# Latent attention in a two-layer hybrid decoder: transposes and normalising one unit later, and a scaling moved from ScalarE to GpSimd

**Trace summary.** One profiled execution on the slowest core, in us unless ns is written; L12 is line 12 of the kernel. 1 busy time (PEld: TensorE's weight loads), 2 busy tenths in 40 slices (PEclk: granted clock), 3 DMA queues, 4 the chain that ended last, 5 costly groups with the idle time before them and its releaser, 6 DMA issues. The chain is left out here.

```text
span 949.9 us, 15423 instructions; the slowest of 8 cores (928.1 to 949.9 us)
## 1 busy us (share of the span) xinstructions
PE 847.2 (89%) x6161; PEld 698.5 (74%) x6161; DVE 533.3 (56%) x1184; ACT 424.3 (45%) x824; POOL 257.9 (27%) x180
## 2 busy tenths in 40 slices
PE   3999999778997797687867999999999999999995
PEld 3988876444564453344536999999999878999995
DVE  3544686468728758813361569999744265444401
ACT  4658137634534455346651465555443134322201
POOL 0268510055504100031011645555655100000000
PEclk9999997767786897899878899999999999999998
DMA  8554561022202200143205654444455599587660
GB/s 239 151 145 95 161 177 25 0 66 69 66 23 79 76 3 1 46 136 132 100 1 147 201 178 174 179 180 164 133 179 184 161 314 291 184 293 264 204 216 23
DMA packets 41520, 129.58 MB, mean 136 GB/s; under 512 B 7268, under 2 KB 21572, under 8 KB 34440
## 3 DMA queue, kind: packets, MB, share of 16 engines
q1 hardware_dynamic: 35560, 110.75, 37.3%
q0 software_dynamic: 5888, 17.83, 6.3%
HBM read 126.96 MB, written 1.09 MB: 135 GB/s over the span
## 5 line engine op out<-in xcount | busy, mean ns | idle before, releaser
L212 POOL TENSOR_TENSOR sb_trunk_weights_lo<-sb_stream_raw,sb_trunk_weights_hi 128x1024 fp32r<-128x1024 f32 (+2 forms) x46 | 115.5, 2512 | 113.9 <-ACT sb_trunk_weights_hi L196 57.0
L196 ACT CAST sb_trunk_weights_hi<-sb_stream_raw 128x2048 fp32r<-128x2048 f32 (+2 forms) x44 | 72.8, 1655 | 71.7 <-PE ps_bank L223 56.6
L357 POOL DMA_INDIRECT sb_stream_raw<-cache_T,sb_page_rows x64 | 68.8, 1074 | 128.5 <-PE ps_bank L1411 114.4
L223 PE MATMUL ps_bank<-sb_trunk_h_lo,sb_trunk_weights_hi 128*128 128x262 f32 x352 | 100.6, 286 | 0.0
L221 PE MATMUL ps_bank<-sb_trunk_h_hi,sb_trunk_weights_lo 128*128 128x262 f32 x352 | 100.4, 285 | 0.0
L222 PE MATMUL ps_bank<-sb_trunk_h_hi,sb_trunk_weights_hi 128*128 128x262 f32 x352 | 100.2, 285 | 0.0
L1931 DVE TENSOR_REDUCE sb_chunk_max<-ps_bank 128x1 f32<-128x512 f32 x64 | 42.0, 656 | 100.6 <-PE ps_bank L1528 97.3
L1528 PE MATMUL ps_bank<-sb_s_powers,sb_queries 97*128 97x512 f32 (+1 forms) x128 | 77.5, 703 | 0.5 <-ACT sb_u_tokens L1671 0.5
L212 DVE TENSOR_TENSOR sb_trunk_weights_lo<-sb_stream_raw,sb_trunk_weights_hi 128x1024 fp32r<-128x1024 f32 (+2 forms) x46 | 52.5, 1141 | 44.1 <-ACT sb_trunk_weights_hi L196 39.8
L1539 PEld LDWEIGHTS ps_bank<-sb_ident,sb_turn_area 128*128 128x128 f32 x176 | 22.8, 161 | 60.9 <-issue 58.4
L221 PEld LDWEIGHTS ps_bank<-sb_trunk_h_hi,sb_trunk_weights_lo 128*128 128x128 f32 x352 | 66.7, 189 | 0.1
(11 more groups left out here) (477 smaller groups left out, 2204.0 us busy)
## 6 DMA issues: line engine op xcount, KB each, us to landing
sb_stream_raw<-f_w_gu SPq DMA_DIRECT2D x28, 1024.0 KB, 4.9
sb_stream_more<-f_w_gu SPq DMA_DIRECT2D x16, 1024.0 KB, 5.6
sb_stream_raw<-f_w_down SPq DMA_DIRECT2D x22, 704.0 KB, 4.5
sb_stream_more<-f_w_down SPq DMA_DIRECT2D x10, 704.0 KB, 5.3
sb_stream_raw<-e_w_out SPq DMA_DIRECT2D x8, 768.0 KB, 6.3
sb_stream_raw<-o_w_in SPq DMA_DIRECT2D x6, 1024.0 KB, 7.9
sb_w_out_swa<-o_w_out SPq DMA_DIRECT2D x8, 512.0 KB, 12.5
sb_x_chunk<-x SPq DMA_DIRECT2D x6, 512.0 KB, 9.6
```

The costliest lines, as they stand in the source:

```text
L196: self.nc.scalar.copy(self.hi[:, n % self.RING, 0:width], self.stream.raw[:, n % SLOTS, 0:width]).then_inc(self.hi_done, 1)
L212: where.tensor_tensor(self.lo[n % self.RING][:, cols], self.stream.raw[:, n % SLOTS, cols], self.hi[:, n % self.RING, cols].bitcast(F32), ...
L223: return self.nc.tensor.matmul(out, hi, x_lo, start=False, stop=stop)
L357: nc.gpsimd.indirect_dma_start(out=ck[:, n % PR, :], out_offset=None, in_=A["cache_T"], in_offset=bass.IndirectOffsetOnAxis(ap=idx[:, n:n ...
```

**Starting point.**

| | us |
|---|---|
| time, median of 3 runs | 948.24 |
| profiled execution, its own time | 951.69 |
| its span, slowest core (core 7) | 949.9 |
| spans of all cores | 928.1 to 949.9 |
| PE / DVE / ACT / POOL busy over the span | 847.2 / 533.3 / 424.3 / 257.9 |
| busy in 250 to 310 us: PE / DVE / ACT / POOL | 53.64 / 36.57 / 27.00 / 20.59, PE clock 0.76 |
| busy in 310 to 370 us | 48.69 / 42.41 / 29.06 / 2.81, PE clock 0.90 |
| busy in 370 to 430 us | 47.54 / 32.89 / 29.44 / 9.49, PE clock 0.90 |
| busy in 430 to 490 us | 46.33 / 26.11 / 36.59 / 3.68, PE clock 0.90 |

**Task.**

```python
def mla_prompt_attn(q_nope, q_rope, ckv, k_rope, w_uk, w_uv):      # prompt: 1024 tokens, 16 heads
    k_nope = jnp.einsum('nsc,chd->nshd', ckv, w_uk)
    v = jnp.einsum('nsc,chd->nshd', ckv, w_uv)
...
        s = (jnp.einsum('nqhd,nshd->nhqs', qn_b, k_nope)
             + jnp.einsum('nqhr,nsr->nhqs', qr_b, k_rope)).astype(jnp.float32) * MLA_SCALE
        s = jnp.where(kpos[None, :] <= qpos[:, None], s, NEG)
        p = jax.nn.softmax(s, axis=-1).astype(v.dtype)
        return jnp.einsum('nhqs,nshd->nqhd', p, v)
...
def mla_sample_attn(q_nope, q_rope, ckv, k_rope, past_ckv, past_kr, w_uk, w_uv):   # one token a core, 8192 cached rows
    q_lat = jnp.einsum('nthd,chd->nthc', q_nope, w_uk)
    s_past = (jnp.einsum('nthc,nlc->nhtl', q_lat, past_ckv)
              + jnp.einsum('nthr,nlr->nhtl', q_rope, past_kr)).astype(jnp.float32) * MLA_SCALE
...
            if layer % 2 == 0:
                z = h @ e_w_in[li]
                y_s5, hr, hi = s5_mixer(u, h0_re, h0_im, ...)      # a complex diagonal scan over the tokens
                past_ckv = cache_mla_ckv[li][page_table].reshape(n, -1, MLA_KV_LORA)     # 64 pages a sample
                mix = jnp.concatenate([y_s5, o.astype(y_s5.dtype)], axis=-1) @ e_w_out[li]
            else:
                ...                                                # sliding-window attention with sinks
            x = x + mix
            f, new_buf = conv_ffn(rmsnorm(x, norm_ffn[layer]), ...)
```

**Patch.** Both chunks of a unit are turned two units after their scores, chunk 0 behind the scores of chunk 0 and chunk 1 behind those of chunk 1; ScalarE's copies out follow that order. `values` of a group's first pair of heads stands one unit later, and the tail of a group holds four turnings instead of three. VectorE normalises a unit after the second maximum of the next unit. GpSimd instead of ScalarE scales the first chunk's probabilities (128x512), and this operation stands between its gathers, behind those of the same unit. Numbers of operations, their sizes and the data moved are the same.

```diff
--- before.py
+++ after.py
@@ -1348,10 +1348,16 @@
                 nc.gpsimd.memset(qrz[:, :, :], 0.0).then_inc(cleared, 1)
                 pool.wait_ge(cleared, 1)
                 nc.gpsimd.memset(qaug[QK:ROWS, :, :], 1.0).then_inc(cleared, 1)
-                for n in range(PR, PAGES):
+                for n in range(PR, PR + 4):
                     gather_T(pool, n)
-                for t in range(STEPS):
-                    gather_rows(pool, t)
+                row_steps = {14: range(4), 22: range(4, 7), 23: range(7, 10), 24: range(10, 14), 25: range(14, STEPS)}
+                for U in range(2 * H):
+                    for n in range(PR + 4 + 4 * U, min(PR + 8 + 4 * U, PAGES)):
+                        gather_T(pool, n)
+                    for t in row_steps.get(U, ()):
+                        gather_rows(pool, t)
+                    pool.wait_ge(r_done, U + 1)
+                    nc.gpsimd.tensor_scalar(prob[2 * U % 4], prob[2 * U % 4], first[:, U % 4:U % 4 + 1], None, ALU.mult).then_inc(p0_done, 1)
 
             def attention_tensor(pe):
                 pe.wait_ge(s_half, 1)
@@ -1611,21 +1617,19 @@
                     U = 2 * HG * g
                     for u in range(2 * HG):
                         scores(U + u, 0)
+                        if u == 6:
+                            values(2 * g)
+                        if u >= 2:
+                            turned(U + u - 2, 0)
+                        scores(U + u, 1)
                         if u >= 2:
                             turned(U + u - 2, 1)
-                        scores(U + u, 1)
-                        if u == 5:
-                            values(2 * g)
-                        if u:
-                            turned(U + u - 1, 0)
                         for f in extra[g].get(u, ()):
                             f()
-                    for i, (q, c) in enumerate(((6, 1), (7, 0), (7, 1))):
+                    for i, (q, c) in enumerate(((6, 0), (6, 1), (7, 0), (7, 1))):
                         if g + 1 < NG:
                             keys(g + 1, i)
                         turned(U + q, c)
-                    if g + 1 < NG:
-                        keys(g + 1, 3)
                     values(2 * g + 1)
                     if g == 2:
                         page_values((6, 7, 8, 9))
@@ -1708,10 +1712,6 @@
                         nc.scalar.activation(shift[:, U % 4:U % 4 + 1], nms[:, k - 1:k], ACT.Exp, scale=-1.0, bias=nms[:, k:k + 1])
                     nc.scalar.activation(prob[C % 4][:, 0:n], bank[:, C % 2, 0:n], ACT.Exp, scale=MLA_SCALE, bias=nms[:, k:k + 1],
                                          accum_out=sums[:, k:k + 1]).then_inc(e_done, 1)
-
-                def scaled(U):
-                    act.wait_ge(r_done, U + 1)
-                    nc.scalar.activation(prob[2 * U % 4], prob[2 * U % 4], ACT.Copy, scale=first[:, U % 4:U % 4 + 1]).then_inc(p0_done, 1)
 
                 def turned_out(U, c):
                     C, n = 2 * U + c, width(U, c)
@@ -1766,25 +1766,22 @@
                 for g in range(NG):
                     U = 2 * HG * g
                     for u in range(2 * HG):
+                        exponential(U + u, 0)
                         for f in ahead[g].get(u, ()):
                             f()
-                        exponential(U + u, 0)
+                        if u >= 2:
+                            turned_out(U + u - 2, 0)
+                        exponential(U + u, 1)
                         if u >= 2:
                             turned_out(U + u - 2, 1)
-                        exponential(U + u, 1)
-                        if u:
-                            turned_out(U + u - 1, 0)
-                        scaled(U + u)
-                        if u == 5:
+                        if u == 6:
                             pair_out(2 * g)
-                    for i, (q, c) in enumerate(((6, 1), (7, 0), (7, 1))):
+                    for i, (q, c) in enumerate(((6, 0), (6, 1), (7, 0), (7, 1))):
                         if g + 1 < NG:
                             keys(g + 1, i)
                         turned_out(U + q, c)
-                        if g + 1 == NG and i < 2:
-                            parts.high_half(act, s_out0 + 1, i)
-                    if g + 1 < NG:
-                        keys(g + 1, 3)
+                        if g + 1 == NG and i in (1, 2):
+                            parts.high_half(act, s_out0 + 1, i - 1)
                     pair_out(2 * g + 1)
                     if g + 1 < NG:
                         values_of_keys(g + 1)
@@ -2080,9 +2077,11 @@
                         maximum(U + u, 1)
                         for f in between[3 * u + 1]:
                             f()
-                        normalise(U + u)
+                        if u:
+                            normalise(U + u - 1)
                         for f in between[3 * u + 2]:
                             f()
+                    normalise(U + 7)
                     for fs in between[24:27]:
                         for f in fs:
                             f()
```

**Forecast.** No engine is full in the attention; its ring of waits bounds it. Gains of 6 to 8 us (VectorE) and perhaps 2 (ScalarE), against 2 us for tails, gave about -7 us: 941 us, 8 times in 10 between 929 and 953.

**After the run.** The edit cost 4.0% of the run time.

| | before | after |
|---|---|---|
| time, median | 948.11 us | 983.37 us |
| profiled execution, span of the slowest core | 949.9 us | 979.7 us |
| PE / DVE / ACT / POOL busy | 847.2 / 533.3 / 424.3 / 257.9 us | 851.1 / 539.6 / 401.2 / 321.7 us |
| the attention's stretch, mean of 8 cores | 282.8 us | 315.6 us |
| last pair of heads copied out, slowest core | 503.8 us | 535.3 us |

The changed kernel is slower: the ratio of the times is 1.0404, with a 95% interval of 1.0308 to 1.0501. The stretch is from the start of the first unit's first maximum to the start of the last unit's first maximum (VectorE's TENSOR_REDUCE of `sb_chunk_max`), read from the timeline of each core. It grew by 32.8 us.

A forecast was written before the change was run, and what follows sets the result against it.

The forecast's parts named there:

- a gain in the waits of VectorE and ScalarE: Inside an attention unit: VectorE's 16.9 us wait for the second exponential and ScalarE's 9.7 us for the inverse both go.
- the ring of scores, maximum, exponential, copy and turning: In the attention: these steps precede the second turning through one bank, unchanged; TensorE waited 19.4 us in 12 such waits.
- 0.6 us a tail: In each tail: a fourth turning and copy cost TensorE about 0.6 us, four times, 2 us.
- the 16.9 us of the forecast: Inside a unit: VectorE stood 10.0 + 6.9 us for the second exponential before normalising; this wait goes.
- 6 to 8 us for VectorE and 2 for ScalarE: In the attention: gains expected from the waits inside a unit that go, the 2 us only perhaps.
- A third to a half of a wait: In the attention: the share of VectorE's 16.9 us wait counted as gain, some 6 to 8 us.
- 1.3 us for its multiplication: GpSimd's scaling, estimated from 2.5 us for 1024 columns; with four gathers 5.6 us in a unit of 6.3 to 7.
- The way to a slower end that it named: GpSimd's gathers or long scaling delay first turnings: 1 us in 20 units, 968 us; slower by over 2% had 0.06.
- The part behind the attention: The trunk after the attention: bound by TensorE, it would merely start earlier.
- ScalarE's scaling, 32 x 0.72 = 23 us: In the attention: this work leaves ScalarE, which mostly waited for a maximum afterwards, so little lies on the path.

**Why the prediction was wrong.**

The forecast was 941 us in 929 to 953, with a gain in the waits of VectorE and ScalarE; 983.37 us were measured, 4.0% slower than before.

**The main cause.** The turnings, moved a chunk's place later on TensorE, with the values and ScalarE's order that go with them, cost 22.8 of the 32.8 us by which the attention grew: with this order alone, scaling and normalising as before the change, the attention's stretch went from 282.8 to 305.6 us and the whole time up by 2.6% (2.1 to 3.0). The step that failed is the sentence that the change leaves the ring of scores, maximum, exponential, copy and turning as it is. It does not, in three ways:

- ScalarE's side work (the sample's exponential, gelu, the gates) came to stand between the exponential and the copy that TensorE's next turning waits for. Moved alone in the kernel before it cost 9.9 us of the stretch; moved back in the kernel with the later turnings it gave 9.1 us. In the diff this is one pair of lines that change places, and the prediction did not price them.
- The values of a group's first pair of heads now stand between the scores and the turning that the next exponential needs. In the unit read ScalarE stood 6.91 us for that turning, where it had stood 2.32 us for its maximum. With the side work moved back, the four pairs of units around the values took 4.8 us longer in all. No run moves the values alone.
- The tails hold a fourth turning, and no key product stands any more between the last turning and the values. The prediction had 0.6 us a tail for this, less what falls away in unit 1, 2 us in all. With the whole change the three tails between the groups took 16.0 us longer, with the later order alone 7.9, and with the side work out of the way 5.3 (0.8, 1.9 and 2.6).

With the side work moved back, the later turnings still cost 13.7 us: 5.3 in the tails, 4.8 around the values, 3.6 in two units whose side work ScalarE does ahead of its exponential again. Putting a key product back between a tail's last turning and the values gave 2.5 us, and up to six buffers for probabilities instead of four 2.1, both at the edge of what the stretch can tell. The rest no run takes away, and its cause stays open. TensorE's waits ahead of turnings and values together grew by 3.0 us only in that kernel; half of the 13.7 us, 6.9, is TensorE being busy longer at a granted clock of 0.85 instead of 0.87. Over the whole change this is 14.6 of the 32.8 us (0.83 instead of 0.87). The kernel before shows the clock's price by itself: its two cores at 0.83 were 9.4 us longer in the attention than the six at 0.88 or 0.89. The prediction has no term for it. That the later turnings bring the lower clock about is likely, as it came with every kernel that has them and not with the side work alone, but no run separates the two.

**The gain that was forecast.** The waits did go: VectorE's wait for the second exponential ahead of its normalising fell from 19.9 us to 1.0 over the whole attention (the 16.9 us of the forecast are those from 250 to 490 us). Little came of it, as VectorE waited for the next scores instead: its idle time ahead of the maxima rose from 100.6 to 135.0 us. With the scaling on ScalarE, normalising and scaling a unit later made the attention 2.1 us shorter than the later turnings alone (303.5 against 305.6 us). The forecast counted 6 to 8 us for VectorE and 2 for ScalarE. A third to a half of a wait is no count of what it is worth; here most of it became the next wait.

**GpSimd.** The prediction took 1.3 us for its multiplication; it measured 1.95 on average, and ScalarE's had been 0.72. The way to a slower end that it named, a first turning that comes late for GpSimd and holds up the next exponential, is there: TensorE waited 37.8 us for GpSimd in 15 waits. It is the second cause, not the first. Giving the scaling back to ScalarE took 12.1 us off the stretch, and adding GpSimd and the later normalising to the later turnings brought 10.0. Normalising early and leaving the scaling on GpSimd cut the wait for it to 7.1 us, but the stretch by 1.9 only: TensorE's waits for ScalarE's copies rose from 28.1 to 50.1 us in its place.

**What held.** The part behind the attention took 446.1 us before and 444.4 after: it merely started later. ScalarE's scaling, 32 x 0.72 = 23 us, left ScalarE (busy time 424.3 to 401.2 us), and little of it was on the path.

From the kernel before to the change in three steps, the later turnings with the side work in its old place cost 13.7 us, the side work 9.1, and GpSimd with the later normalising 10.0. They add up to 32.8 us because each is the step from one kernel to the next, so the sum is no check on them. Taken away from the whole change one at a time, the side work gave 7.2 us and GpSimd's scaling 12.1.

The Trainium skill, "Perfetto Trace Analysis", section Optimization Strategy, says that the same gap repeating on the engine that should be saturated can mean too few buffers. TensorE, the busiest engine here, has such a gap ahead of its turnings. With up to six probability buffers for four it shrank by 1.1 us only (41.1 to 40.0 us in the stretch, mean of 8 cores), and the stretch by 2.1, so these buffers are not what it lacked; a second bank for the turnings was not tried.

**What to carry to other kernels.**

When an in-order engine's list is changed, write down for each wait what now stands between its producer and its consumer on every engine, side work included; a pair of lines that change places can cost as much as a slow operation. A long matmul group that comes to stand between scores and the turning that another engine needs can hold that engine up while all sizes stay the same. Idle time ahead of one operation can be idle time that stood ahead of another, as here with turnings and values, so count all of an engine's idle time, and its busy time and granted clock beside it. And a wait that goes is worth nothing until the next one in the same ring is known: here VectorE's waits for ScalarE turned into waits for TensorE.

**What the runs showed of the hardware that was not expected.**

GpSimd's multiplication of 128x512 by a column took one of three durations in 29 of 32 cases (1.58, 1.66 to 1.74, 2.17 to 2.26 us), and in those read it went by what VectorE ran beside it. Timeline of GpSimd in the changed kernel:

```profile
308.03 1.58 POOL L1360 TENSOR_SCALAR sb_turn_area<-sb_turn_area,sb_unit_first 128x512 f32<-128x512 f32 x1
...
325.06 2.19 POOL L1360 TENSOR_SCALAR sb_turn_area<-sb_turn_area,sb_unit_first 128x512 f32<-128x512 f32 x1 [4.80 <-DVE sb_unit_first L1941]
331.67 1.73 POOL L1360 TENSOR_SCALAR sb_turn_area<-sb_turn_area,sb_unit_first 128x512 f32<-128x512 f32 x1 [4.41 <-DVE sb_unit_first L1941]
```

and of VectorE, beside that of 325.06:

```profile
325.21 0.69 DVE L1917 TENSOR_TENSOR sb_s_work<-sb_s_work 128x520 f32<-128x520 f32 x1
325.82 1.10 DVE L1794 TENSOR_TENSOR sb_s_work<-sb_s_work 128x520 f32<-128x520 f32 x1
```

That of 308.03 ran beside VectorE's operations of which one operand lies in PSUM (L1890, L1891) and took 1.58 us; one at 429.30, with VectorE idle, took 1.58 as well. That of 331.67 began together with VectorE's own multiplication of the second chunk (L1942, 0.48 us), which the same inverse releases, and took 1.73. That of 325.06 also met additions and products of two SBUF operands (L1917, L1794) and took 2.19. VectorE can pay too: its L1794 at 325.82 took 1.10 us where L1917, of the same size and also beside GpSimd, took 0.69. On the profiled core of the kernel before, without GpSimd's multiplication, every operation of this form and size takes 0.69 or 0.70 us; in the changed kernel 6 of 32 take 1.10 to 1.18.

The Trainium skill, "GPSIMD Engine Reference", section Specifications, says that GpSimd shares its SBUF interfaces with VectorE and contends with VectorE instructions in a two-port mode or with two SBUF inputs. By that rule, the trace agrees: 1.58 us beside a PSUM operand, 2.19 beside two from SBUF. The same page, section Engine selection, calls a one-input operation on GpSimd roughly line-rate; here the measurement decides, with 1.58 us undisturbed against VectorE's 0.48 us for the same size.
